# Softmax denominators of dilated attention: added over key tiles on VectorE, summed over partitions on TensorE once a head

## What was changed

The matmuls with the ones go out of the units (those of the memory units stay). VectorE adds the probabilities of a head's key tiles in float32 into `acc[:, 1]`, one unit behind the bias, with the validity of the tiles before the core's own tokens as a factor. At the head's end ScalarE rounds the sum to bfloat16 (into row 7 of `ocatT`, which is unused until then), VectorE writes the rest as a second bfloat16 part to `Elow`, and four 512-column matmuls with the ones sum both parts over the partitions into two banks. ScalarE makes the reciprocal in these banks by halves, and VectorE multiplies by halves.

```diff
+                def denominators(h):
+                    for half in range(2):
+                        ps = begin(("den", h, half))
+                        e.wait_ge(e_high, h + 1)
+                        e.matmul(ps[:, :], lhsT=vones[:, VOWN, :], rhs=ocatT[:, 7, half * 512:(half + 1) * 512], start=True, stop=False)
+                        e.wait_ge(e_low, h + 1)
+                        e.matmul(ps[:, :], lhsT=vones[:, VOWN, :], rhs=Elow[:, half * 512:(half + 1) * 512],
+                                 start=False, stop=True).then_inc(full[PS["den", h, half][0]], 1)
...
-                        e.matmul(ov[:, 1, :], lhsT=vones[:, VOWN, :], rhs=pt[:, 256:512], start=True, stop=False)
-                        ins = e.matmul(ov[:, 1, :], lhsT=vones[:, V16A, :], rhs=pt[:, 0:256], start=False, stop=True)
...
-                            e.matmul(den, lhsT=vones[:, VOWN, :], rhs=pc, start=True, stop=False)
-                            ins = e.matmul(den, lhsT=vones[:, valid, :], rhs=pp, start=False, stop=True)
...
                         weighted(*SEQ[n - LAG])
+                    if u[0] > 0 and unit_index(n) == 1:
+                        denominators(u[0] - 1)
...
                             for j in range(15):
                                 wo_mm(c, 0, held[c], j)
+                            if c == 2:
+                                denominators(7)
...
+                def high_part(h):
+                    e.wait_ge(e_added, e_nth[h, "r16", 3])
+                    if h >= 1:
+                        wait_full(e, ("den", h - 1, 1))
+                    e.copy(out=ocatT[:, 7, :], in_=acc[:, 1, :]).then_inc(e_high, 1)
+                def reciprocals(h, steps):
+                    for half in range(2):
+                        ps = bank(("den", h, half))
+                        wait_full(e, ("den", h, half))
+                        e.activation(out=ps[:, :], in_=ps[:, :], func=AF.Ln).then_inc(act_step, 1)
+                        steps += 1
+                        e.wait_ge(act_step, steps)
+                        e.activation(out=ps[:, :], in_=ps[:, :], func=AF.Exp, scale=-1.0).then_inc(rden, 1)
+                    return steps
...
-                        to = acc[:, :, i:i + 4 * 255 + 1:4]
-                        ins = e.tensor_tensor(out=to, in0=ps[:, :].rearrange("p (a q) -> p a q", a=2), in1=to, op=ALU.add)
+                        to = acc[:, 0, i:i + 4 * 255 + 1:4]
+                        ins = e.tensor_tensor(out=to, in0=ps[:, 0:256], in1=to, op=ALU.add)
...
+                def add_probabilities(h, kind, i, steps):
...
+                    e.wait_ge(p_ready[s], p_nth[key])
+                    if kind == "r1":
...
+                            ins = e.tensor_tensor(out=to, in0=ptv[:, :, 0, :], in1=ptv[:, :, 1, :], op=ALU.add)
+                    else:
+                        e.wait_ge(e_added, e_nth[key] - 1)
+                        if kind == "r4":
+                            to = sums[:, i:i + 4 * 255 + 1:4].rearrange("p (b q) -> p b q", b=2)
+                            e.tensor_tensor(out=to, in0=ptv[:, :, 0, :], in1=to, op=ALU.add).then_inc(dve_step, 1)
+                            steps += 1
+                            e.wait_ge(dve_step, steps)
+                            e.scalar_tensor_tensor(out=to[:, 0, :], in0=ptv[:, 0, 1, :], scalar=validf[:, VR4H:VR4H + 1],
+                                                   in1=to[:, 0, :], op0=ALU.mult, op1=ALU.add)
+                            ins = e.tensor_tensor(out=to[:, 1, :], in0=ptv[:, 1, 1, :], in1=to[:, 1, :], op=ALU.add)
+                        else:
+                            to = sums.rearrange("p (i c) -> p c i", c=16)[:, 4 * i:4 * i + 4, :]
+                            e.scalar_tensor_tensor(out=to, in0=pt[:, 0:256].rearrange("p (c i) -> p c i", i=64),
+                                                   scalar=validf[:, V16A:V16A + 1], in1=to, op0=ALU.mult,
+                                                   op1=ALU.add).then_inc(dve_step, 1)
+                            steps += 1
+                            e.wait_ge(dve_step, steps)
+                            ins = e.tensor_tensor(out=to, in0=pt[:, 256:512].rearrange("p (c i) -> p c i", i=64), in1=to, op=ALU.add)
+                    ins.then_inc(e_added, 1)
+                def low_part(h):
+                    e.wait_ge(e_high, h + 1)
+                    if h >= 1:
+                        wait_full(e, ("den", h - 1, 1))
+                    for j in MEM_OF[h]:
+                        wait_free(e, ("mn", j))
+                    e.tensor_tensor(out=Elow[:, :], in0=acc[:, 1, :], in1=ocatT[:, 7, :], op=ALU.subtract).then_inc(e_low, 1)
                 def head_norm(h):
-                    e.wait_ge(rden, h + 1)
-                    e.tensor_tensor(out=ocatT[:, h, :], in0=acc[:, 0, :], in1=acc[:, 1, :], op=ALU.mult).then_inc(normed, 1)
+                    wait_free(e, ("pv", h, "r16", 3))
+                    for half in range(2):
+                        cs = slice(half * 512, (half + 1) * 512)
+                        e.wait_ge(rden, 2 * h + half + 1)
+                        e.tensor_tensor(out=ocatT[:, h, cs], in0=bank(("den", h, half))[:, :], in1=acc[:, 0, cs],
+                                        op=ALU.mult).then_inc(free[PS["den", h, half][0]], 1)
...
                     add_bias(*u)
+                    if n >= 1:
+                        steps = add_probabilities(*SEQ[n - 1], steps)
                     if h > 0 and unit_index(n) == LAG:
                         head_norm(h - 1)
...
                             weighted_evac(*SEQ[n - LAG])
+                    if h > 0 and unit_index(n) == 0:
+                        low_part(h - 1)
```

More of the change, by code:

```diff
@@ L157, in build_program @@
     rdm = A("rdm", [128, 512], F32, 157 * K)
+    Elow = A("Elow", [128, 1024], BF16, 157 * K)
     Vt = A("Vt", [128, 45, 128], BF16, 173 * K)
@@ L306, in build_program @@
         p_ready = [sem(f"p_ready{i}") for i in range(4)]
-        rdm_ready, rden, normed = sem("rdm_ready"), sem("rden"), sem("normed")
+        rdm_ready, rden = sem("rdm_ready"), sem("rden")
+        e_added, e_high, e_low = sem("e_added"), sem("e_high"), sem("e_low")
         ln1_var, ln1_std, x1_piece, xb_piece = sem("ln1_var"), sem("ln1_std"), sem("x1_piece"), sem("xb_piece")
@@ L322, in wait_free, with wait_normed @@
             e.wait_ge(free[PS[name][0]], PS[name][1])
+        def wait_normed(e, heads):
+            for half in range(2):
+                wait_free(e, ("den", heads - 1, half))
+        e_nth = {}
+        for u in SEQ:
+            if u[1] != "mem":
+                e_nth[u] = len(e_nth) + 1
         p_nth, p_n = {}, [0] * 4
@@ L461, in wo0_feed @@
                         if t == 2 and k == 6:
-                            e.wait_ge(normed, 7)
+                            wait_normed(e, 7)
                         ins = e.matmul(ps[:, :], lhsT=ocatT[:, k, t * 128:(t + 1) * 128], rhs=woc[0][:, k, :],
@@ L536, in weighted @@
                     ps = begin(("pv", h, kind, i))
-                    ov = ps[:, :].rearrange("p (a q) -> p a q", a=2)
+                    ov = ps[:, 0:256]
                     if i == 0:
@@ L547, in weighted @@
                         for a in range(2):
-                            e.matmul(ov[:, 0, 128 * a:128 * a + 128], lhsT=Vt[:, 37 + 2 * i + a, :],
+                            e.matmul(ov[:, 128 * a:128 * a + 128], lhsT=Vt[:, 37 + 2 * i + a, :],
                                      rhs=pt[:, 256 + 128 * a:384 + 128 * a], start=True, stop=False)
@@ L551, in weighted @@
                                 j = 2 * a + ci
-                                e.matmul(ov[:, 0, 64 * j:64 * j + 64], lhsT=Vt[:, 21 + 4 * i + j, :],
-                                         rhs=pt[:, 64 * j:64 * j + 64], start=False, stop=(ci == 1))
-                        e.matmul(ov[:, 1, :], lhsT=vones[:, VOWN, :], rhs=pt[:, 256:512], start=True, stop=False)
-                        ins = e.matmul(ov[:, 1, :], lhsT=vones[:, V16A, :], rhs=pt[:, 0:256], start=False, stop=True)
+                                ins = e.matmul(ov[:, 64 * j:64 * j + 64], lhsT=Vt[:, 21 + 4 * i + j, :],
+                                               rhs=pt[:, 64 * j:64 * j + 64], start=False, stop=(ci == 1))
                     else:
@@ L559, in weighted @@
                                 vcur, vprev = 2 * i + blk + 1, 2 * i + blk
-                                valid = VR1H if vprev == 0 else VOWN
                             else:
                                 vcur, vprev = 9 + 4 * (blk + 1) + i, 9 + 4 * blk + i
[L563 to L567, removed]
-                            e.matmul(den, lhsT=vones[:, VOWN, :], rhs=pc, start=True, stop=False)
-                            ins = e.matmul(den, lhsT=vones[:, valid, :], rhs=pp, start=False, stop=True)
-                    ins.then_inc(full[PS["pv", h, kind, i][0]], 1)
+                            num = ov[:, blk * 128:(blk + 1) * 128]
```

(82 more changed lines are left out.)

## The computation

```python
for window, dilation in DIL_PATTERNS:          # (128, 1), (512, 4), (2048, 16)
    o, l = dilated_pattern_attn(q, k, v, rel_bias, dilation, window // dilation)
    outs.append(o)
    lses.append(l)
w = jax.nn.softmax(jnp.stack(lses, 0), axis=0)
return jnp.sum(w[..., None] * jnp.stack(outs, 0), axis=0)
...
scores = scores + bias
scores = jnp.where(valid, scores, jnp.finfo(jnp.float32).min)
e = jnp.exp(scores - m)
den = e.sum(-1)
out = jnp.einsum('bhrnqk,bhrnkd->bhrnqd', e, vb) / den[..., None]
lse = m[..., 0] + jnp.log(den)
```

## Baseline

| what | value |
|---|---|
| time, median of 3 runs | 1661.71 us (1659.57 to 1662.84) |
| profiled execution | 1665.93 us; span of its slowest core 1664.4 us |
| TensorE (PE) busy | 1616.2 us, 97% |
| VectorE (DVE) busy | 497.1 us, 30% |
| ScalarE (ACT) busy | 265.8 us, 16% |
| attention units, first and last matmul with the ones | 336.6 and 637.1 us after the span's start |
| TensorE's waits for `Vt<-vd`, from 330 to 650 us | 4.5 us, 3 times, longest 2.2 us |

### Profiler output for the unedited kernel

One profiled execution on the slowest core, in us unless ns is written; L12 is line 12 of the kernel. 1 busy time (PEld: TensorE's weight loads), 2 busy tenths in 40 slices (PEclk: granted clock), 3 DMA queues, 4 the chain that ended last, 5 costly groups with the idle time before them and its releaser, 6 DMA issues.

```text
span 1664.4 us, 26510 instructions; the slowest of 8 cores (1654.3 to 1664.4 us)
## 1 busy us (share of the span) xinstructions
PE 1616.2 (97%) x10774; PEld 1001.6 (60%) x10774; DVE 497.1 (30%) x837; ACT 265.8 (16%) x466; POOL 98.9 (6%) x145
## 2 busy tenths in 40 slices
PE   5999899999999999999999999999999999999996
PEld 2788787455555555444444444444444478888886
DVE  0062110155566567981000111110000011111177
ACT  0210101244444342341000000000000000000000
POOL 3100000000000000000010010000000000001000
PEclk9999999999999999999999999999999999999999
DMA  9999979339888394546458486444444265497533
GB/s 144 157 170 162 156 99 121 73 60 121 122 126 147 79 299 107 186 128 126 76 88 135 76 119 103 76 76 76 77 76 76 51 193 81 70 112 99 98 137 133
DMA packets 154334, 191.83 MB, mean 115 GB/s; under 512 B 54975, under 2 KB 99775, under 8 KB 152680
## 3 DMA queue, kind: packets, MB, share of 16 engines
q0 software_dynamic: 64336, 125.58, 48.5%
q1 hardware_dynamic: 86796, 59.85, 13.4%
q10 hardware_dynamic: 3084, 4.72, 2.1%
HBM read 281.30 MB, written 39.10 MB: 193 GB/s over the span
## 4 chain that ended last, share of the span: by engine, by line
PE 79%; DMA 7%; DVE 5%; SPq 5%; issue 2%; POOL 1%; ACT 1%; DVEq 0%; ACTq 0%; POOLq 0%
PE psf L365 45%; PE psf L665 18%; PE psf L449 9%; SPq L1311 4%; DMA kvs<-wkv 2%; DMA xTo<-xTo 2%; DMA vd<-vst 2%; PE psf L463 2%; DMA Vt<-vd 1%; PE psf L374 1%; DVE xr L1080 1%; DVE xr L1096 1%; PE psf L592 1%; SPq L1288 1%; DVE xr L1100 1%
## 5 line engine op out<-in xcount | busy, mean ns | idle before, releaser
L365 PE MATMUL psf<-x1T,gu 128*128 128x512 bf16 x2816 | 610.0, 380 | 2.0 <-ACT x1T L829 2.0
L365 PEld LDWEIGHTS psf<-x1T,gu 128*128 128x128 bf16 x2816 | 275.8, 98 | 335.1 <-issue 4.6
L1123 DVE TENSOR_TENSOR hTa<-psf,sgt 128x512 bf16<-128x512 f32 x58 | 40.1, 692 | 360.8 <-PE psf L365 360.8
L847 ACT ACTIVATE sgt<-psf 128x512 f32<-128x512 f32 x82 | 49.0, 597 | 517.4 <-PE psf L365 517.4
L449 PE MATMUL psf<-xTh,ring 128*128 128x512 bf16 x512 | 126.1, 379 | 0.0
L449 PE MATMUL psf<-xTo,ring 128*128 128x512 bf16 x512 | 125.4, 379 | 0.0
L665 PE MATMUL psf<-wdA,hTa 128*128 128x256 bf16 x1024 | 117.0, 273 | 0.0
L665 PE MATMUL psf<-wdB,hTa 128*128 128x256 bf16 x1024 | 117.0, 273 | 0.0
L365 PE MATMUL psf<-ring,xTh 128*128 128x256 bf16 x1024 | 112.4, 273 | 0.1
L365 PEld LDWEIGHTS psf<-ring,xTh 128*128 128x128 bf16 x1024 | 100.1, 98 | 12.0 <-issue 0.2
L665 PEld LDWEIGHTS psf<-wdA,hTa 128*128 128x128 bf16 x1024 | 100.2, 98 | 11.8
(11 more groups left out here) (163 smaller groups left out, 1407.9 us busy)
## 6 DMA issues: line engine op xcount, KB each, us to landing
gu<-wgu POOLq DMA_DIRECT2D x44, 1024.0 KB, 8.8
wdA<-wd POOLq DMA_DIRECT2D x16, 704.0 KB, 16.6
wdB<-wd POOLq DMA_DIRECT2D x12, 704.0 KB, 19.8
xTh<-xTh POOLq DMA_DIRECT2D x8, 1024.0 KB, 42.9
ring<-winqk POOLq DMA_DIRECT2D x8, 1024.0 KB, 30.9
wob<-wout POOLq DMA_DIRECT2D x4, 2048.0 KB, 25.7
woc<-wob POOLq DMA_DIRECT2D x8, 1024.0 KB, 12.1
vd<-vst SPq DMA_DIRECT2D x96, 64.0 KB, 21.9
```

The lines of the kernel that those rows point to most:

```text
L365: ins = e.matmul(ps[:, 0:width], lhsT=lhs(k), rhs=rhs(k), start=(k == 0), stop=(k == n - 1))
L847: e.activation(out=sg_of(n)[:, :], in_=bank(name)[:, :], func=AF.Silu).then_inc(free[PS[name][0]], 1)
L1123: e.tensor_tensor(out=hT_ap(f, slice(tb * 512, (tb + 1) * 512)), in0=bank(name)[:, :], in1=sg_of(n)[:, :], op=ALU.mult).then_inc(free[PS[n ...
```

## A guess before measuring

TensorE was taken to set the attention's pace. First head 2.6 us, three load-bound heads 2, three others about 1 each, last head -1: some 6.5 us less, 1655.2 us, range 1649.5 to 1663.5.

## Measured

The edit hardly moved the run time (+0.34%).

The kernel became slower: 1670.34 us against 1662.28 us (medians of 18 executions each), and with the executions left out in which a whole die's clock was held down, here and in the times of all experiments below, the changed kernel's median is 1668.75 us and the ratio 1.0034, 95% interval 1.0021 to 1.0048, that is 3.5 to 8.0 us more.

What follows compares the result with a forecast made beforehand.

Steps and rivals of the forecast that it cites:

- The columns: Attention units: denominator columns out save TensorE 2.6 us a head, four 128x512 matmuls cost 0.86 back, net 1.7 a head.
- VectorE's prices: Attention, VectorE: 0.62 us per 256 strided elements, about 1.5 for three r4 additions, about 34 us a head against TensorE's 35.5.
- the price of that lag: At a head's end: VectorE lags and TensorE waits up to a microsecond for the low part; three other heads gain about 1.
- the load-bound heads: The three heads after the first wait for Vt's transfer (4.5 us in all), so gain only about 0.6 us each, 2 together.
- the last one: The last head, with its extra xc0 additions: gains nothing or loses 1 us, entered in the sum as -1.
- The way to slower: Attention: strided additions dearer, VectorE 39 us a head, TensorE stopped some 1.5 us in five heads: 1669 us; slower 0.13.

## Afterwards

### Why the prediction was wrong

The main cause of the slowdown: at each head's end the denominators come out of a chain through three engines that work in order (VectorE's last additions, ScalarE's cast 1.05 us, VectorE's subtraction 1.23, TensorE's matmuls, ScalarE's reciprocals 2.4, VectorE's division 1.4), VectorE comes to it 1.7 us late, and TensorE, which waited for nothing here before, stands for it at every boundary. On a core with no other disturbance the attention lost 15.1 us of matmuls and got 18.8 us of standing: 329.5 us became 333.0.

Step by step:

- The columns. That the change takes 0.22 us a unit from TensorE and gives four 512-column matmuls a head back was right: 21.1 us out and 6.0 in within the attention.
- VectorE's prices. 0.62 us for 256 strided elements and about 1.5 us for an r4 unit's three additions were right (0.62 and 1.48 us measured); all its work of a head was put too high (34 us, 30.8 of 38.7 measured). That VectorE would lag at a head's end was right too: the next head's first bias starts 1.7 us after its scores.
- The step that failed is the price of that lag: "TensorE to wait up to a microsecond for the low part", counted in the sum with some 0.7 us in three heads of eight. TensorE stood 1.9 us at the denominators in all seven boundaries (13.4 us), about 0.6 us in five of them again for a Q evacuation that came late behind the same queues, and 2.4 us more at other waits. The sum held some 2 us for this standing, and about 7 together with the load-bound heads and the last one; 18.8 came. So on the same core, from a head's first scores to the next head's, the first head got 2.2 us shorter (2.6 forecast), each of the next five 0.7 to 0.9 longer, the seventh 0.1 and the last 1.8 longer.
- That it is this chain, and not the place of the matmuls, was shown by runs. With the low part left out the attention took 319.1 us, 13.7 less than with it, and the kernel 1656.85 us, 0.24% under the kernel before; only 3.0 of the 13.7 are matmuls left out. With the additions of seven units in twelve left out, so that VectorE wasn't late, the attention fell by 11.1 us with all of the chain's instructions in place. With the denominators moved one unit later it stayed at 334.4 us, and with the subtraction moved behind the next bias as well at 333.6: the wait for the sums vanished, and waits as long for PSUM banks took its place, first behind a late bias, then behind ScalarE's reciprocals. Whether some order of ScalarE's queue (the reciprocals behind the Q evacuation, for one) hides all of it was not tried.
- The heads held up by loads. The gain in three heads was held to about 0.6 us because they wait for the load of Vt. The 4.5 us of these waits were the slowest core's; four others had 0.9 to 3.1 and three had none, so the limit was too low for those, an error to the other side. After the change, with heads that got no shorter, no core waits for Vt. The waits returned where the attention did: without the low part two cores waited 2.4 and 4.8 us for Vt.
- The way to slower, 1669 us, was named with another mechanism: VectorE full, 39 us a head, and banks freed late; that its figure lies near the measured time is luck. VectorE was busy 31 of 40 us over a head. But it was full just before the boundary (12.58 of 13.1 us while the r16 units run), so a queue that is on average free was late at the one moment that counted.
- Two costs were not in the sum at all. After the standing at the last boundary the granted clock fell on five of eight cores, whose attention took 334.7 to 335.7 us where 333 was the rest's (on the two with 335.7 a late load of the bias table had added a microsecond of standing). And the last head's division, later by the same chain, released the layer norm's load later: four cores lost 0.8 to 1.9 us in the output projection beyond the 0.5 of all; with the load released by the last pv matmul and the last addition that stage took 92.3 us everywhere.

By the means over the cores of the two profiled executions the attention gave 3.0 and the output projection 1.2 us, together 4.2 of the 5.6 us that the ratio stands for, and within its interval (3.5 to 8.0). What stands ahead of the attention, which the change leaves as it was, took 2.2 us less in the second of them, so their spans alone would show less; the mean span of a core over all executions that count rose by 4.9 us, from 1655.4 (22 executions, taken with the experiments) to 1660.3 (11). How much of the rest is the slowest core's alone is not shown.

### What to carry to other kernels

Work that is taken out of a pipelined loop and done once at a boundary can become a chain of latencies: before counting the saving, follow one boundary through the queues of all engines, with what each still has in front of it, and compare the end with the moment at which the busiest engine asks for the result. If the chain is longer than the buffers bridge, moving its consumer may only move the wait to the next shared resource, as it did twice here; make the chain shorter (one part in place of two took 13.7 us out here), or make the late engine arrive on time. And look for what the last link releases besides its result: a load hung on it here.

### What the runs showed of the hardware that was not expected

- Standing need not be one long pause to cost clock. On core 0 TensorE waited 2.04 and then 1.09 us with one matmul between; the granted clock then went from 1.00 to 0.50, that is from 2.4 to 1.2 GHz, for about 3 us, and 128x512 matmuls took 0.63 us in place of 0.38. On cores 1, 5 and 6 two waits of 1.1 us came ahead of the same fall; on 2, 3 and 7 the clock stayed up after two just as long. The Trainium skill (TensorE: Matmul & The Clock Gate, "Part 1: The HAM clock gate") has the clock at these two levels only; the trace agrees, the windows with 0.81 and 0.84 being those in which it changed.
- A wait of TensorE costs more than the trace gives as its length: 1.58 us of waits in two pieces held the stream up for 1.92 us.
- Splitting an addition in two is dear on VectorE: 128 strided elements took 0.39 us (0.46 with the factor), 256 took 0.61 to 0.63. The Trainium skill (VectorE: DVE Perf Modes, "The TRN2 errata") speaks of a fixed cost per instruction that many small operations pay each; the trace agrees, half the elements saving 0.22 to 0.24 us of 0.61 to 0.63.
